# The rounding of weight slabs moved from POOL to ACT in a two-layer hybrid recurrent decoder step

**Trace summary.** The page is one execution under the profiler, slowest core; times in us unless marked ns, Lnnn a source line. Parts: engine busy times, 40 slices in busy tenths (PEclk is TensorE's granted clock), DMA queues, the critical chain, the costliest instruction groups (busy, mean ns, idle before and its releaser), DMA issues. The chain is left out here.

```text
span 2853.3 us, 47939 instructions
## 1 busy us (share of the span) xinstructions
PE 2567.6 (90%) x20358; PEld 2443.5 (86%) x20358; DVE 1224.0 (43%) x1537; ACT 442.8 (16%) x824; POOL 1402.6 (49%) x728
## 2 busy tenths in 40 slices
PE   4988899889988889999779798998999887999996
PEld 3878898889978889999758798888899787999996
DVE  4664513251742853233147634231427438332332
ACT  2421122020120010000024221310211210000001
POOL 1431234456445657776524322344554464677773
PEclk8998999999998989999979898999999998999998
DMA  8720113123223312222286101132241142223222
GB/s 303 254 66 23 30 38 115 49 74 107 80 64 109 93 60 85 86 90 81 63 315 210 40 23 30 44 105 71 70 127 49 60 128 67 77 83 93 89 79 72
DMA packets 126318, 264.01 MB, mean 93 GB/s; under 512 B 9617, under 2 KB 68497, under 8 KB 124305
## 3 DMA queue, kind: packets, MB, share of 16 engines
q1 hardware_dynamic: 126096, 260.86, 29.3%
HBM read 239.65 MB, written 21.17 MB: 91 GB/s over the span
## 5 line engine op out<-in xcount | busy, mean ns | idle before, releaser
L668 PE MATMUL gemm_psum<-h_hi_lo,w_hi_lo 128*128 128x272 f32 x12000 | 1638.3, 296 | 75.5 <-DVE h_hi_lo L1203 46.7
L668 PEld LDWEIGHTS gemm_psum<-h_hi_lo,w_hi_lo 128*128 128x128 f32 x12000 | 1566.1, 194 | 127.5 <-issue 90.5
L641 POOL TENSOR_TENSOR w_hi_lo<-w_raw,consts 128x1024 fp32r<-128x1024 f32 (+3 forms) x362 | 616.8, 1704 | 1385.7 <-PE gemm_psum L668 1250.1
L643 POOL TENSOR_TENSOR w_hi_lo<-w_raw,w_hi_lo 128x1024 fp32r<-128x1024 f32 (+3 forms) x362 | 786.6, 2173 | 28.4
L1833 ACT ACTIVATE tiles<-gemm_psum 128x544 f32<-128x544 f32 (+1 forms) x188 | 116.4, 624 | 1208.1 <-PE gemm_psum L668 1207.8
L668 PE MATMUL gemm_psum<-ffn_hi_lo,w_hi_lo 128*128 128x272 f32 x2112 | 266.5, 288 | 0.0
L668 PEld LDWEIGHTS gemm_psum<-ffn_hi_lo,w_hi_lo 128*128 128x128 f32 x2112 | 266.1, 188 | 0.0
L668 PE MATMUL gemm_psum<-o_hi_lo,w_hi_lo 128*128 128x272 f32 x1152 | 159.4, 294 | 18.4 <-POOL w_hi_lo L643 18.4
L1816 DVE TENSOR_TENSOR tiles<-gemm_psum,tiles 128x544 f32<-128x544 f32 x44 | 31.9, 725 | 319.4 <-PE gemm_psum L668 319.4
L668 PEld LDWEIGHTS gemm_psum<-o_hi_lo,w_hi_lo 128*128 128x128 f32 x1152 | 150.8, 192 | 20.2 <-POOL w_hi_lo L643 19.9
L1833 ACT ACTIVATE scratch<-mix_psum 128x512 f32<-128x512 f32 (+3 forms) x112 | 59.2, 547 | 410.1 <-PE mix_psum L947 196.6
(11 more groups left out here) (233 smaller groups left out, 2110.4 us busy)
## 6 DMA issues: line engine op xcount, KB each, us to landing
w_raw<-in_w_gu SPq DMA_DIRECT2D x88, 512.0 KB, 3.5
tiles<-in_w_ada SPq DMA_DIRECT2D x64, 512.0 KB, 4.9
w_raw<-in_w_merge SPq DMA_DIRECT2D x48, 384.0 KB, 3.0
w_raw<-in_w_first SPq DMA_DIRECT2D x34, 512.0 KB, 3.7
w_raw<-in_w_ret SPq DMA_DIRECT2D x32, 512.0 KB, 3.5
w_raw<-in_w_hg SPq DMA_DIRECT2D x32, 512.0 KB, 3.6
w_raw<-in_w_merge SPq DMA_DIRECT2D x48, 256.0 KB, 2.7
w_raw<-in_w_dn SPq DMA_DIRECT2D x32, 384.0 KB, 3.1
```

The source lines that it names most:

```text
L641: pool.tensor_tensor(hi, src, ones[:, 0:1].broadcast_to([P, words]), ALU.mult).then_inc(hi_done, 1)
L643: pool.tensor_tensor(lo, src, hi.bitcast(F32), ALU.subtract).then_inc(split_done, 1)
L668: mm = pe.matmul(GP[:, 2 * (tile % 2) + h, 0:HALF], whl[:, n % 2, a, j * P:(j + 1) * P], rhs[:, b, step, h * HALF:(h + 1) * HALF], start=s ...
```

**Old kernel.**

- median of 3 runs: 2861.84 us (2857.17 to 2862.52)
- the profiled execution: 2855.05 us, span 2853.3 us
- PE busy: 2567.6 us (90%)
- DVE busy: 1224.0 us (43%)
- ACT busy: 442.8 us (16%)
- POOL busy: 1402.6 us (49%)
- POOL, high parts (L641): 362 instructions, 616.8 us, mean 1704 ns
- POOL, low parts (L643): 362 instructions, 786.6 us, mean 2173 ns
- POOL idle until a merge slab landed: 33.9 us, 5 times
- window 1040 to 1080 us (feed-forward): PE 40.00 us busy, POOL 28.33, DVE 16.95, ACT 1.95
- window 320 to 360 us (mixer): PE 34.65 us busy, POOL 5.25, DVE 18.21, ACT 7.39

**Computes.**

```python
mod = (silu(c) @ w_ada[l] + b_ada[l])[:, None, :]
sh_m, sc_m, gt_m, sh_f, sc_f, gt_f = jnp.split(mod, 6, axis=-1)
h = _rmsnorm(x, norm_mix[l]) * (1.0 + sc_m) + sh_m
# _token_mixers: proj = h @ w_in; three causal mixers on its columns (gated delta rule,
# retention, HGRN2), 4 heads of 128 each, then
branch = jnp.einsum('blnv,nvd->blnd', ob, w_branch)
merged = jnp.sum(sigmoid(cols['merge']) * branch, axis=2)
x = x + gt_m * (merged @ w_out)
h = _rmsnorm(x, norm_ffn[l]) * (1.0 + sc_f) + sh_f
gu = h @ w_gate_up
x = x + gt_f * ((silu(gu[..., :D_FF]) * gu[..., D_FF:]) @ w_down)
# after both layers: y = _rmsnorm(x, final_norm), and the new states are returned
```

**Modification.** ACT forms the high part of each slab with a copy, and POOL only subtracts. ACT rounds the first two slabs of a layer at the head of its program. The others it rounds at the point of its own order where it follows the last step of the slab two places ahead; for that its feed starts at slab 0 and its fills are also put into the conv, merge and feed-forward parts.

```diff
@@ gpsimd
                 for n, (source, kt) in enumerate(SLABS):
                     words = kt * P
-                    if n >= 2:
-                        pool.wait_ge(slab_done, n - 1)
-                    pool.wait_ge(landed[n % 2], landed_by[n])
+                    pool.wait_ge(hi_done, n + 1)
                     src, hi, lo = raw[:, n % 2, 0:words], whl[:, n % 2, 0, 0:words], whl[:, n % 2, 1, 0:words]
-                    pool.tensor_tensor(hi, src, ones[:, 0:1].broadcast_to([P, words]), ALU.mult).then_inc(hi_done, 1)
-                    pool.wait_ge(hi_done, n + 1)
                     pool.tensor_tensor(lo, src, hi.bitcast(F32), ALU.subtract).then_inc(split_done, 1)
@@ scalar
-                feed = Feed(CONV_END)
+                feed = Feed(0)
+                rounded = [0]
+
+                def round_slab():
+                    n = rounded[0]
+                    if n == len(SLABS):
+                        return
+                    rounded[0] += 1
+                    words = SLABS[n][1] * P
+                    if n >= 2:
+                        act.wait_ge(slab_done, n - 1)
+                    act.wait_ge(landed[n % 2], landed_by[n])
+                    f(whl[:, n % 2, 0, 0:words], raw[:, n % 2, 0:words], ACT.Copy).then_inc(hi_done, 1)
 
                 def fill(n, limit):
-                    for tile in feed.whole(n, limit):
-                        evacuate(tile)
+                    for tile, step in feed.take(n, limit):
+                        slab, j, kt = TILES[tile][2][step]
+                        if j == kt - 1:
+                            round_slab()
+                        if tile >= CONV_END and step == len(TILES[tile][2]) - 1:
+                            evacuate(tile)
@@
+                for _ in range(2):
+                    round_slab()
                 act.wait_ge(sig("params_landed"), 16)
                 f(neg_a, PR[0:H, P_ALOG:P_ALOG + 1], ACT.Exp).then_inc(sig("a_exp"), 1)
@@
                 high_parts(0)
+                fill(KD, CONV_END)
@@ conv_input
                         act.wait_ge(sig("conv_done"), n - 2)
+                    fill(KD, CONV_END)
                     wait_tile(n)
@@
                 for i in range(KD):
                     k.next(sig("merged"))
+                    fill(H, BASE["out"])
                     f(HH[:, 0, i, :], MG[:, i, :], ACT.Copy).then_inc(sig("m_hi"), 1)
 
+                drain(BASE["silu0"])
                 k.next(sig("x_sums"))
@@
                     for i in range(KF):
                         k.next(sig("ffn_slot_free"))
-                        take(BASE[f"silu{half}"] + 2 * i, FT[:, 0, :], ACT.Silu)
+                        tile = BASE[f"silu{half}"] + 2 * i
+                        fill(KD, len(TILES))
+                        take(tile, FT[:, 0, :], ACT.Silu)
+                        fill(KD, len(TILES))
+                    fill(KD * KF, len(TILES))
```

**After the run.** New time over old: 0.9964, so close to no change.

The changed kernel takes 2848.82 us (median of 10 runs, 2840.34 to 2856.97) against 2859.39 us for the kernel before on the same chips: ratio 0.9964, 95% interval 0.9953 to 0.9974. It is 0.36% faster. The profiled execution took 2851.95 us, span 2850.1 us.

A forecast was written before the change was run, and what follows sets the result against it. The prediction took TensorE as saturated in long product-only stretches, and its 47.0 us of waits for POOL as bounding the gain there. Sum: 2862 + 46 (layer starts) + 15 (ACT's order) - 30 (both credits) = 2893 us, within 2866 to 2920.

The forecast's parts named there:

- the 15 us credited for the work that POOL gives up: In the mixers: VectorE instructions overlapping POOL gain from its giving up 616.8 us; 15 us credited, an estimate.
- terms for the layer starts: Start of each layer: ACT's first two roundings delay squares and modulation; 24 and 22 us lost, 46 together.
- ACT's order: Short branch slabs: in-order ACT waits for a merge or norm, leaving slab and TensorE waiting; 15 us charged.
- 15 us for shorter waits for a slab: Where TensorE waits for POOL's low parts: 15 us credited out of 47.0 us of waits.
- The strongest way to the other side: Mixers 70 us or more shorter, all POOL waits gone: about 2835 us; any faster result was given 0.06.
- Its bound: TensorE's waits for POOL's low parts: at most 47.0 us, 33.9 of it POOL waiting for slabs to land.

**Why the prediction was wrong.**

The prediction was 2893 us, slower; the change took the kernel from 2859.4 to 2848.8 us, 0.36% faster. The step that failed is one term of its sum, the 15 us credited for the work that POOL gives up. The terms for the layer starts and for ACT's order missed as well, but by less.

**The main cause: POOL's idle time is worth far more to VectorE than was credited.** The prediction gave 15 us for POOL giving up 616.8 us of work, as an estimate that no row fixed, and 15 us for shorter waits for a slab. When POOL was given a product of that size back, at a place where no slab waits for it, the changed kernel went from 2848.8 to 2919.5 us: POOL's freedom is worth about 70.7 us. The figure is not exact for the change itself, as POOL was then busy 1429.6 us against 1402.6 before the change, at other moments, and the raw slots were refilled later; but PE's waits for a slab moved by only 4.9 us of it (31.3 to 36.2).

Many of VectorE's instructions, those with two SBUF operands among them, are held up until the POOL instruction beside them has ended. A 128x568 multiply-add took 1370 ns on average before, 811 after, and 1231 with POOL's load put back, and VectorE's 1537 instructions took 1224.0, 1033.8 and 1190.5 us. In the mixers the products wait for VectorE, so part of this time is on the path: PE's waits that VectorE or its sequencer ended were 158.1, 124.4 and 160.5 us in the three kernels, and the put-back load cost 31.4 and 31.6 us in the mixers of the two layers and nothing in the feed-forward parts. The clock takes a share: with the load back, TensorE's idle time grew by 43.4 us and its busy time, at the same 20358 instructions, by 19.7 us, with a granted clock of 0.940 over the profiled span in place of 0.948.

The strongest way to the other side that the prediction named, POOL's freed time shortening the mixers by 70 us, was this mechanism at this size; it was taken for unlikely. It was named together with all waits for POOL vanishing, of which 31.3 us stayed, and its 2835 us does not follow from its terms: 2862 + 46 + 15 - 70 - 47 is 2806.

The Trainium skill, "SBUF — State Buffer", section "Who interferes with whom", states that a VectorE instruction with two SBUF inputs contends with a GpSimd instruction that reads SBUF, and that one with at most one SBUF input, outside the two-port modes, does not. The trace agrees on both: a 128x32 sum of two SBUF operands took 1227 ns on average before and 192 after, and the product just ahead of it, of the same 128x32 with one operand in PSUM, 191 and 192, though in the kernel before 46 of its 48 cases ran beside POOL.

**The price at the layer starts: right place, 46 us foretold, 32.2 us seen in the trace.** ACT's wait for the first two slabs ahead of its squares did put the first product back, by 17.1 and 15.1 us, not 24 and 22. Three things were missed. The chain from the first square to the modulation ran in 22.2 us in layer 1 and 22.3 in layer 2, not 24. Slab 0 of layer 2 was there 1.9 us sooner than before (1456.24 and 1458.17 us). And the steps from modulation to the first product fell from 9.5 to 4.7 us in layer 1 and from 8.1 to 4.7 in layer 2, since POOL's split no longer ran beside them: a 128x72 VectorE instruction there fell from 1.55 to 0.23 us. Moving the two roundings behind the adaLN copies took the kernel to 2807.1 us, 41.7 us less than the changed one and 1.8% less than the kernel before. The price is real, but the 41.7 us are not the price alone: in that kernel the first product came 2.2 us earlier than before the change, and some 8.5 us of the gain came in the mixers of layer 1, for a cause that stays open.

**ACT in order: another cost than the one foretold, and of its size by luck.** The prediction charged 15 us for the short branch slabs. In that stage PE's wait for POOL moved little (18.4 to 19.3 us on the products of the branch values). The cost that the runs show lay in the levels of the gated delta solve, where a 1.06 us rounding, an ACT table load and an evacuation stand ahead of a copy that PE waits for. PE stood 2.05 us at one such place; 1.2 us after it went on, the granted clock fell to 1.2 GHz for 10.2 us. Doing the copies first gave 2832.6 us, 16.2 us less than the changed kernel, and the full 2.4 GHz over the 24 us around that place, in which the mean had been 0.79 of it.

**Waits for POOL: 15 us foretold, 15.7 seen** (47.0 to 31.3 us). Its bound was read loosely: of the 33.9 us in which POOL waited for merge slabs to land, 13.6 us fall inside TensorE's waits for POOL. What the shorter way of a slab is worth in time no run shows. With late first roundings, copies first, and POOL about as busy as before, the kernel took 2871.8 us, 0.5% over the kernel before: PE waited 11.5 us less for POOL, but 15.6 us more for VectorE.

Against the changed kernel the three effects that were tried singly, 41.7 us at the starts, 16.2 us in the levels and 70.7 us from POOL, leave a net gain of 12.8 us; 10.6 us was measured. That the two are so near is in part luck. The kernel with all three edits took 2871.8 us, 10 us more than 2848.8 - 41.7 - 16.2 + 70.7 = 2861.6, so the effects are not strictly additive, and what is left of the change in that kernel costs 12 us against the kernel before.

**What to carry to other kernels.**

Price the work taken off POOL by the VectorE instructions that overlap it, not by POOL's own waits: compare the same VectorE line's shortest and mean duration in the profile (809 and 1370 ns here), and ask whether that line is on the path. Here it was in the mixers and not in the feed-forward parts. Where work moves to an engine that runs in program order, look at what stands behind it in that order: a wait for a transfer placed ahead of hidden work exposes that work, and a 1 us job ahead of a small copy that TensorE waits for can cost it clock as well.

**What the runs showed of the hardware.**

VectorE waits for the whole POOL instruction; it is not slowed in proportion. The 128x568 multiply-add took 809 to 815 ns in all 72 cases of the changed kernel. In the kernel before, 20 of the 72 began while POOL was at work and took 2815 to 2826 ns; each ended 606 to 611 ns after that POOL instruction had ended. With POOL's load put back 20 cases took 2320 to 2324 ns, and they too ended 606 to 610 ns after POOL's instruction. The 128x32 sum, which takes 192 ns alone, took 447 to 1685 ns beside POOL before the change in 46 of 48 cases and ended 46 to 49 ns after POOL's instruction every time. A 128x544 cast of one SBUF tile was held up in the same way, ending 298 to 300 ns after it.

A wait of 2.05 us in the solve was followed, 1.2 us later, by 10.2 us at a granted clock of 1.2 GHz; six products in it took 1.71 us, where they take 1.00 at 2.4 GHz.
